# Differential attention: combining two softmax maps on VectorE instead of in the transposing matmuls

**Profile.** How to read it: one execution, slowest core, us unless ns; L and a number is a source line. 1 busy time by engine, 2 the same in 40 slices (tenths; PEclk the granted TensorE clock), 3 DMA queues, 4 the chain that set the end, 5 groups by cost and what they waited for, 6 DMA issues and landing times.

```text
span 3152.8 us, 44415 instructions
## 1 busy us (share of the span) xinstructions
PE 3034.3 (96%) x16112; PEld 2575.0 (82%) x16112; DVE 1748.1 (55%) x2983; ACT 1093.7 (35%) x1553; POOL 1419.0 (45%) x1692
## 2 busy tenths in 40 slices
PE   8799999999999999999998989899999999999999
PEld 6697668888888879999998787567988877898887
DVE  6568874555555516878887724664433344343333
ACT  4432324444444433333333433454322122231211
POOL 5143444444444446878842223001545554655553
PEclk9899999999999999999999999999999999999999
DMA  6034774555555558999995212100333322232322
GB/s 190 21 101 140 276 284 166 183 187 187 188 187 188 184 199 301 344 364 343 363 370 212 74 41 74 34 1 1 107 101 95 98 94 80 81 107 94 100 87 80
DMA packets 181436, 498.54 MB, mean 158 GB/s; under 512 B 17432, under 2 KB 68760, under 8 KB 178712
## 3 DMA queue, kind: packets, MB, share of 16 engines
q1 hardware_dynamic: 87728, 311.69, 29.6%
q10 hardware_dynamic: 71016, 117.45, 10.5%
q0 software_dynamic: 22528, 67.19, 5.7%
HBM read 431.78 MB, written 64.49 MB: 157 GB/s over the span
## 4 chain that ended last, share of the span: by engine, by line
PE 87%; DVE 6%; DMA 3%; ACT 2%; POOL 2%; issue 2%; ACTq 0%; SPq 0%; DVEq 0%
PE ps L584 25%; PE ps L585 24%; PE ps L586 24%; PE ps L807 3%; PE ps L981 2%; PE ps L968 2%; PE ps L775 2%; PE ps L994 1%; DVE nb L1980 1%; DMA abuf<-act_dram 1%; DMA unit_raw<-w_units 1%; POOL value_rows L552 1%; POOL picked L544 1%; PE ps L784 1%; DVE std L1591 1%
## 5 line engine op out<-in xcount | busy, mean ns | idle before, releaser
L526 POOL TENSOR_TENSOR unit_lo<-unit_raw,unit_hi 128x256 fp32r<-128x256 f32 x1432 | 1058.5, 773 | 1554.7 <-ACT unit_hi L1108 1554.0
L584 PE MATMUL ps<-hn_hi,unit_hi 128*128 128x512 f32 (+1 forms) x2344 | 922.2, 393 | 33.3 <-DVE hn_lo L1606 15.9
L585 PE MATMUL ps<-hn_lo,unit_hi 128*128 128x512 f32 (+1 forms) x2344 | 898.5, 383 | 0.0
L586 PE MATMUL ps<-hn_hi,unit_lo 128*128 128x512 f32 (+1 forms) x2344 | 898.2, 383 | 0.0
L1108 ACT ACTIVATE unit_hi<-unit_raw 128x1024 fp32r<-128x1024 f32 x486 | 505.9, 1055 | 465.9 <-DMA unit_raw<-w_units 357.9
L584 PEld LDWEIGHTS ps<-hn_hi,unit_hi 128*128 128x128 f32 x2344 | 444.7, 190 | 161.1 <-issue 42.2
L586 PEld LDWEIGHTS ps<-hn_hi,unit_lo 128*128 128x128 f32 x2344 | 444.0, 189 | 86.7
L585 PEld LDWEIGHTS ps<-hn_lo,unit_hi 128*128 128x128 f32 x2344 | 445.0, 190 | 83.1 <-issue 3.8
L584 PE MATMUL ps<-gp_hi,unit_hi 128*128 128x384 f32 x1024 | 344.0, 336 | 7.7 <-DVE gp_lo L1911 7.6
L585 PE MATMUL ps<-gp_lo,unit_hi 128*128 128x384 f32 x1024 | 342.9, 335 | 0.0
L586 PE MATMUL ps<-gp_hi,unit_lo 128*128 128x384 f32 x1024 | 342.8, 335 | 0.0
(11 more groups left out here) (276 smaller groups left out, 4264.7 us busy)
## 6 DMA issues: line engine op xcount, KB each, us to landing
unit_raw<-w_units SPq DMA_DIRECT2D x486, 512.0 KB, 3.6
araw<-ada_units SPq DMA_DIRECT2D x96, 512.0 KB, 5.7
act_dram<-stage ACTq DMA_DIRECT2D x32, 1024.0 KB, 6.3
gate_dram<-gst ACTq DMA_DIRECT2D x16, 1536.0 KB, 6.7
gbuf<-gate_dram ACTq DMA_DIRECT2D x16, 1536.0 KB, 22.0
abuf<-act_dram ACTq DMA_DIRECT2D x32, 768.0 KB, 8.7
x<-x_t SPq DMA_DIRECT2D x8, 256.0 KB, 5.8
picked<-act_dram,act_at POOLq DMA_INDIRECT x128, 7.1
```

What stands on the lines that cost most here:

```text
L526: last = nc.gpsimd.tensor_tensor(lo[:, u % RING, cols], raw[:, u % RING, cols], hi[:, u % RING, cols].bitcast(F32), ALU.subtract)
L584: mm(dst, wh, ah, start=start, stop=False)
L585: mm(dst, wh, al, start=False, stop=False)
L586: return mm(dst, wl, ah, start=False, stop=stop)
```

**Timings so far.**

- time, median of 3: 3178.61 us
- profiled execution, its own time: 3154.95 us
- its span: 3152.8 us
- TensorE busy over the span: 3034.3 us (96%)
- VectorE busy: 1748.1 us (55%)
- ScalarE busy: 1093.7 us (35%)
- attention rounds: from about 1990 to 2170 us
- of 2050 to 2100 us: TensorE, VectorE, ScalarE busy: 50.00, 34.57, 28.78 us
- granted TensorE clock from 2000 to 2150 us: 1.00
- one reciprocal of the row sums (VectorE, line 2022): 167 ns
- one copy of a transposed map (ScalarE, line 1509): 809 ns

**Task.**

```python
def _diff_attend(q, k, v, lam):
    s = jnp.einsum("bqmhd,bkmhd->bmhqk", q, k, preferred_element_type=jnp.float32) * (HEAD_DIM ** -0.5)
    p = jax.nn.softmax(s, axis=-1)
    a = (p[:, 0] - lam * p[:, 1]).astype(v.dtype)
    return jnp.einsum("bhqk,bkhd->bqhd", a, v, preferred_element_type=jnp.float32)
```

**Modification.** The scores of a map are written in full before those of the other. VectorE scales the whole second map and combines it with the whole first one, and these two steps are put between and behind the two maxima of the next round. TensorE then does six plain transposes. `share` is gone.

```diff
@@ TensorE @@
-                for keys in (slice(0, T), slice(T, KEYS)):
-                    for m in range(2):
-                        if a and keys.start == 0:
-                            pe.wait_ge(at_exp, 2 * (a - 1) + m + 1)
-                        rows = slice(64 * ((h + m) % 2), 64 * ((h + m) % 2) + 64)
+                for m in range(2):
+                    if a:
+                        pe.wait_ge(at_exp, 2 * (a - 1) + m + 1)
+                    rows = slice(64 * ((h + m) % 2), 64 * ((h + m) % 2) + 64)
+                    for keys in (slice(0, T), slice(T, KEYS)):
                         last = mm(SD[m][:, keys], Qd[rows, 4 * m + h // 2, qt * P:(qt + 1) * P],
                                   Kd[rows, 4 * m + h // 2, keys], start=True, stop=True)
-                        if keys.stop == KEYS:
-                            last.then_inc(at_s, 1)
+                    last.then_inc(at_s, 1)
 
             def at_transpose(a):
 
-                pe.wait_ge(at_p, 2 * a + 1)
+                pe.wait_ge(at_p, a + 1)
                 if a:
                     pe.wait_ge(at_pt, a)
-                for k in range(TT):
-                    cols = slice(k * P, (k + 1) * P)
-                    for m in range(2):
-                        mm(TD[:, cols], Ed[:, a % 2, m, cols], share[:, a % 2, m, :], start=m == 0, stop=m == 1)
-                pe.wait_ge(at_p, 2 * a + 2)
-                for k in range(TT, KTS):
+                for k in range(KTS):
                     cols = slice(k * P, (k + 1) * P)
                     last = nc.tensor.transpose(TD[:, cols], Ed[:, a % 2, 0, cols], ident)
@@ VectorE @@
-            def at_share(a):
+            def at_second(a):
 
                 st = stats[:, a % 2]
                 dve.wait_ge(at_exp, 2 * a + 2)
-                if a >= 2:
-                    dve.wait_ge(at_t, a - 1)
                 link(V.reciprocal(st[:, :, 3], st[:, :, 2]))
-                V.tensor_scalar(share[:, a % 2, 0, :], ident, st[:, 0, 3:4], None, ALU.mult)
-                V.tensor_scalar(share[:, a % 2, 1, :], ident, st[:, 1, 3:4], lamt[:, 69:70], ALU.mult, ALU.mult)\
-                    .then_inc(at_p, 1)
+                link(V.tensor_scalar(Ed[:, a % 2, 1, :], Ed[:, a % 2, 1, :], st[:, 1, 3:4], lamt[:, 69:70], ALU.mult,
+                                     ALU.mult))
 
             def at_combine(a):
 
-                st, far = stats[:, a % 2], [Ed[:, a % 2, m, T:KEYS] for m in range(2)]
-                link(V.tensor_scalar(far[1], far[1], st[:, 1, 3:4], lamt[:, 69:70], ALU.mult, ALU.mult))
-                V.scalar_tensor_tensor(far[0], far[0], st[:, 0, 3:4], far[1], ALU.mult, ALU.add).then_inc(at_p, 1)
+                V.scalar_tensor_tensor(Ed[:, a % 2, 0, :], Ed[:, a % 2, 0, :], stats[:, a % 2, 0, 3:4],
+                                       Ed[:, a % 2, 1, :], ALU.mult, ALU.add).then_inc(at_p, 1)
...
             for a in range(N_AT):
                 h, qt = a // TT, a % TT
-                at_share(a)
+                if a + 1 < N_AT:
+                    at_max(a + 1, 0)
+                at_second(a)
+                if a + 1 < N_AT:
+                    at_max(a + 1, 1)
                 at_combine(a)
-                if a + 1 < N_AT:
-                    at_max(a + 1)
```

More of the change, by code:

```diff
@@ L239, in build_program @@
         PTd = [at(f"PTd{h}", off, [P, KTS, T]) for h, off in enumerate((R0 + 12 * KB, 68 * KB))]
-        share = at("share", 66 * KB, [P, 2, 2, P])
         ob = at("ob", 64 * KB, [P, T])
@@ L1994, in _, with at_max @@
             SD = [ps[:, 2 * m:2 * m + 2, :].rearrange("p b n -> p (b n)")[:, 0:KEYS] for m in range(2)]
[L1996 to L1999, removed]
+            def at_max(a, m):
+                dve.wait_ge(at_s, 2 * a + m + 1)
+                V.reduce_max(stats[:, a % 2, m, 0:1], SD[m], AX_X, negate=True).then_inc(at_m, 1)
             dve.wait_ge(cs_in, 16)
@@ L2005, in _ @@
                 else:
-                    at_max(0)
+                    for k in range(2):
+                        at_max(0, k)
                 if m:
```

**Estimate beforehand.** TensorE bounds the attention before, at about 5.4 us a round; afterwards a loop through VectorE takes about 5.95. Over 32 rounds that costs 17 us: 3178.6 + 17 = 3195.6 us, expected 3195, range 3180 to 3208.

**Outcome.** The kernel now needs 1.1% more time.

The changed kernel takes 3211.15 us (median of four runs, 3200.93 to 3218.73) against 3178.28 us before (median of four). The ratio is 1.0108, with a 95% interval of 1.008 to 1.0136: about 33 us slower.

A forecast was written before the change was run, and what follows sets the result against it.

The forecast's parts named there:

- TensorE was the bound before and stops being it: In the 32 attention rounds: TensorE, busy without a gap at about 5.4 us a round, gives way to a loop through VectorE.
- The new loop of 5.95 us a round: Attention round: first map's scores, maximum, reciprocal, scaling, second maximum, combining, six transposes, 5.8 us, plus perhaps 0.15 for handovers.
- the value matmuls and row means fit into the wait: In each attention round, value matmuls and row means fit into the loop's wait; no size was given.
- About 17 us for the loop: Over 32 attention rounds, about 5.95 instead of 5.4 us each costs 17 us; the rest of the kernel doesn't move.
- A lower clock in TensorE's new gaps would add to it: In the attention rounds, a lower TensorE clock would add to the 17 us; no size was given.
- The scores lose their overlap when written map by map: TensorE's scores in each round: one map takes 1.43 us, both between 2.3 and 2.8 us instead of 1.49.
- TensorE's own work, put at 4.9 us: In each attention round, TensorE's own work falls only to about 4.9 us, from a round of about 5.4.
- The strongest way to a time that is not slower: One map's scores take 0.75 us, loop 5.3, kernel about 3175; chances 0.10 faster by over 0.3%, 0.22 within 0.3%.

**Why the prediction was wrong.**

The kernel was forecast to become 17 us slower, from 3178.6 to 3195 us, with a range up to 3208 us. It became 33 us slower (3211 us). The main cause of the slowdown is the order on VectorE: the scaling and combining of one round were put between and behind the maxima of the next. The transposes of a round then wait for the next round's scores, both of their maxima and the combining, and the scores after that wait for the transposes. With only this order undone, and the same instructions on every engine, the kernel takes 3160.5 us, ratio 0.9945 to the kernel before, instead of 1.0108. The loop costs in two ways. Of the 35.8 us by which the attention grew, 20.3 us is the loop at full clock, and 15.5 us is the lower clock that TensorE is granted when it waits in every round.

- **TensorE was the bound before and stops being it: right.** The chain of waits before was TensorE alone, at 5.53 us a round on average. After the change TensorE idles 59 us waiting for the combining.
- **The new loop of 5.95 us a round: right in its path, slightly short.** Measured at full clock it is 6.11 us. The six transposes were taken at the pace of a running sequence, 0.66 us; starting from idle they take 0.87 us, and behind other matmuls they took 0.79 us. The scores took 1.50 and not 1.43 us. Each maximum took 0.96 us; the forecast had 0.93, where the kernel before already shows 0.951. The scaling took 0.69 us against 0.67. The combining took 1.01 us by its record, as forecast, though the pace named for it (that of the maximum, 951 ns for 768 columns) would have given 1.12. That the value matmuls and row means fit into the wait held at full clock: with the waits filled by idle matmuls, whose results nothing reads, 31 rounds took 6.14 us each.
- **About 17 us for the loop: close, partly by luck.** With TensorE's waits filled by idle matmuls, so that its clock stayed at 1.00, the attention took 20.3 us more than before the change and the kernel 14 us more. The forecast had both rounds about 0.15 us too short, 5.4 against 5.53 on average before the change and 5.95 against 6.11 after it, and this cancels in the difference.
- **"A lower clock in TensorE's new gaps would add to it": this is the step that failed. It was named but left without a price, and the sum was taken at full clock.** In the changed kernel the granted clock was 0.71 for the first 42 us of rounds and between 0.83 and 0.96 after, where the kernel before had 1.00. A round at the lower level takes 8.15 us instead of 6.11, because the scores and transposes in the loop take 4.41 us instead of 2.37. Filling the waits took 15.5 us off the attention and 18 us off the kernel's time. That is the missing half. The prediction had what a price needs: its loop held 1.43 + 0.66 = 2.1 us of TensorE's work, which doubles at the lower level. Were a quarter of the 32 rounds run there, that adds 17 us, and 67 us were it all of them; a range that ends 13 us above the forecast left no room for either. The Trainium skill, TensorE: Matmul & The Clock Gate, Part 1, "What's actually happening", says that the slow clock is the default and that activity releases it. These runs agree: the same loop with idle matmuls in its waits ran at 1.00, without them at 0.71 to 0.96.
- **The scores lose their overlap when written map by map, 2.3 to 2.8 us instead of 1.49: wrong, but it moved nothing.** With this part alone put into the kernel before, the time was the same (ratio 1.0001) and the eight score records still took 1.50 us, in pairs that start 0.013 us apart. In the changed kernel, too, all eight take 1.50 us, and the first maximum starts only 0.02 us after the last of them. The loop had been summed with 1.43 us for one map alone; that both maps together take 1.50 us is luck for the sum. It also means that the new order brings the first maximum nothing. TensorE's own work, put at 4.9 us with the scores at 2.3 (at 2.8 it would have been 5.4), is about 4.1 us: an estimate from 1.50 for the scores, 1.91 for the values and 0.66 for six transposes. The loop doesn't rest on it. The Trainium skill, TensorEngine Tiling (Array Packing), "Key Properties", says that tiles of the array can run their matmuls in parallel; the 1.50 us for 1,536 columns, against 1.91 us for 1,024 columns of full height, and the paired starts agree.
- **The strongest way to a time that is not slower (one map's scores alone in 0.75 us): didn't happen.** The first maximum started 1.52 us after the scores did. Matmuls of 64 rows are not quick by themselves but by running in pairs: behind a pair of 64-row records with 512 columns the next pair starts 0.43 us later, and behind one full-height record with 512 columns the next one starts 0.43 us later too.

**What to carry to other kernels.**

Where work is moved from a saturated engine to one that has room, its place in the queue can decide whether the move pays: here the same VectorE instructions gave 0.9945 ahead of the next round's maxima and 1.0108 between and behind them. Write the new loop down piece by piece, from an engine back to itself, and keep the old bottleneck's work out of it. If TensorE will then wait in each round and its work is part of the loop, price the loop at the lower clock as well, and let the range reach to it.

**What the runs showed of the hardware.**

- Adding idle matmuls sped the kernel up: the changed kernel took 3192.9 us with them and 3211.2 us without, with a granted clock of 1.00 against 0.71 to 0.96 in the rounds.
- The clock can fall in a stretch where TensorE still works most of the time. In the changed kernel it was 1.00 from 2120 to 2140 us, with TensorE busy for 13.73 of the 20 us. Then, behind a wait of 1.83 us for the combining, no longer than that of the round ahead, the eight score records took 2.60 us instead of 1.50. What exactly made it fall there was not tried.
- The order in which two score maps on different halves of the rows are issued made no difference: 1.50 us for all four matmuls, both ways. Written map by map, they did not run in the order of the program: the trace has the 512-column matmuls of both maps ahead of the 256-column ones of both, in pairs that start 0.013 us apart. The first map is complete hardly earlier than the second: in one round of the changed kernel the two maps were signalled at 2079.48 and 2079.54 us, 1.57 and 1.63 us after the first record's start.
- On VectorE, float32 combining (`scalar_tensor_tensor`) went from 484 ns for 256 columns to 1009 ns for 768, or 1.03 ns for each further column; scaling (`tensor_scalar`) went from 406 to 679 ns, or 0.53 ns.
